# Expert weights in runs of two neighbouring rows per partition, with the gather and the turns read at a step of two

**Profiler page.** The page is one execution under the profiler, slowest core; times in us unless marked ns, Lnnn a source line. Parts: engine busy times, 40 slices in busy tenths (PEclk is TensorE's granted clock), DMA queues, the critical chain, the costliest instruction groups (busy, mean ns, idle before and its releaser), DMA issues.

```text
span 938.2 us, 14412 instructions
## 1 busy us (share of the span) xinstructions
PE 873.0 (93%) x5098; PEld 564.5 (60%) x5099; DVE 393.0 (42%) x818; ACT 285.3 (30%) x586; POOL 45.1 (5%) x52
## 2 busy tenths in 40 slices
PE   5799999998999999989999999999999999999994
PEld 3798679996799998754344434444443444344432
DVE  6666455536666676553203230322132123212234
ACT  3354324645554554212121211222121212121210
POOL 2402010000010000400000000000000000000000
PEclk9999999999889999999999999999999999999998
DMA  8944212442004447948999999997899999999911
GB/s 272 325 179 180 104 77 109 158 183 89 0 1 180 180 179 308 365 135 331 376 387 391 404 385 390 400 400 293 344 381 395 399 391 385 400 400 392 386 61 45
DMA packets 73757, 252.35 MB, mean 269 GB/s; under 512 B 6817, under 2 KB 14066, under 8 KB 73730
## 3 DMA queue, kind: packets, MB, share of 16 engines
q1 hardware_dynamic: 71376, 249.72, 69.4%
q10 hardware_dynamic: 2354, 2.30, 0.8%
HBM read 250.95 MB, written 1.05 MB: 269 GB/s over the span
## 4 chain that ended last, share of the span: by engine, by line
PE 52%; DVE 5%; issue 1%; ACT 0%; DVEq 0%
PE ps L1785 36%; PE ps L1754 7%; PE ps L1747 6%; DVE gate L1430 2%; PE ps L1800 2%; DVE xg L1329 1%; PE ps L1724 0%; PE ps L1813 0%; DVE rt L1341 0%; DVE stats L1264 0%; DVE acc L1471 0%; DVE acc L1467 0%; PE ps L1483 0%; PE ps L1716 0%; DVE acc L1461 0%
## 5 line engine op out<-in xcount | busy, mean ns | idle before, releaser
L1785 PE MATMUL ps<-raw,xg 128*64 128x512 f32 x640 | 140.5, 593 | 7.4 <-DVE xg L1329 7.4
L1517 PE MATMUL ps<-hi_h,whi 128*128 128x256 f32 (+1 forms) x448 | 130.0, 290 | 8.5 <-DVE wlo L941 7.6
L1519 PE MATMUL ps<-hi_h,wlo 128*128 128x256 f32 (+1 forms) x448 | 129.0, 288 | 0.0
L1518 PE MATMUL ps<-lo_h,whi 128*128 128x256 f32 (+1 forms) x448 | 128.8, 287 | 0.0
L941 DVE TENSOR_TENSOR wlo<-raw,whi 128x512 fp32r<-128x512 f32 x144 | 100.7, 741 | 48.2 <-ACT whi L656 45.0
L1430 DVE TENSOR_REDUCE gate<-ps 128x512 f32<-128x1024 f32 x16 | 19.6, 1225 | 229.2 <-PE ps L1800 229.2
L1785 PE MATMUL ps<-raw,hid 128*64 128x512 f32 x512 | 113.4, 595 | 0.0
L1785 PEld LDWEIGHTS ps<-raw,xg 128*64 128x64 f32 x640 | 46.8, 137 | 94.2 <-issue 94.2
L1517 PEld LDWEIGHTS ps<-hi_h,whi 128*128 128x128 f32 x448 | 86.1, 192 | 10.5 <-DVE wlo L941 9.2
L656 ACT CAST whi<-raw 128x512 fp32r<-128x512 f32 (+1 forms) x144 | 83.3, 620 | 22.9 <-PE ps L1519 18.8
L1519 PEld LDWEIGHTS ps<-hi_h,wlo 128*128 128x128 f32 x448 | 86.1, 192 | 0.0
(11 more groups left out here) (311 smaller groups left out, 1139.7 us busy)
## 6 DMA issues: line engine op xcount, KB each, us to landing
raw<-in_w_down_e_dram SPq DMA_DIRECT2D x64, 1024.0 KB, 7.9
raw<-in_w_up_e_dram SPq DMA_DIRECT2D x48, 1024.0 KB, 11.1
raw<-in_w_gate_e_dram SPq DMA_DIRECT2D x32, 1024.0 KB, 8.8
gate_x<-in_w_gate_e_dram SPq DMA_DIRECT2D x32, 1024.0 KB, 11.2
raw<-in_w_in_dram SPq DMA_DIRECT2D x28, 1024.0 KB, 9.7
up_x<-in_w_up_e_dram SPq DMA_DIRECT2D x16, 1024.0 KB, 15.6
raw<-in_w_branch_m_dram SPq DMA_DIRECT2D x4, 1024.0 KB, 8.1
raw<-in_w_branch_a_dram SPq DMA_DIRECT2D x4, 1024.0 KB, 8.0
```

The lines of the kernel that those rows point to most:

```text
L1517: mm(o, w1, hi[:, k, c0:c0 + n], start=(k == 0), stop=False)
L1518: mm(o, w1, lo[:, k, c0:c0 + n], start=False, stop=False)
L1519: last = mm(o, w2, hi[:, k, c0:c0 + n], start=False, stop=(k == KB - 1))
L1785: last = mm(ps[r0:r0 + SLOTS, bank0 + c, :], lhs[:, k, :], w[:, k % 2, 512 * c:512 * c + 512], start=(q == 0), stop=(q == 3))
```

**Timings so far.**

| what | value |
|---|---|
| device time, median of 3 executions (lowest to highest) | 936.25 us (934.33 to 941.87) |
| span of the profiled execution | 938.2 us |
| TensorE matmul busy | 873.0 us (93%) |
| TensorE weight load busy | 564.5 us (60%) |
| VectorE busy | 393.0 us (42%) |
| ScalarE busy | 285.3 us (30%) |
| HBM read | 250.95 MB, 269 GB/s over the span |
| DMA packets | 73757, of which 73730 under 8 KB |
| gather: matmuls (L1754) | 544, in 17 gathers |
| down product: matmuls (L1785, `hid`) | 512, in 16 units |
| stretch 480 to 560 us: TensorE busy, DMA share, moved | 77.47 us, 1.01, 390 GB/s |

**Reference program.**

```python
def group_moe(x, w_router, router_bias, w_gate, w_up, w_down):
    ...
    y = jnp.zeros((xt.shape[0], dm), f32)
    for e in range(N_EXPERTS):
        h = jax.nn.silu(xt @ w_gate[e]) * (xt @ w_up[e])
        y = y + combine[:, e:e + 1] * (h @ w_down[e]).astype(f32)
    return y.astype(x.dtype).reshape(bsz, length, dm)
```

**Modification.** Partition p of a quarter now holds rows 2p and 2p + 1 of the 256, which are neighbours in memory (8 KB in one run), in place of rows p and 128 + p. So block k = 2q + j of the stationary operand must hold the channels 256q + 2i + j (i = 0 to 127): the gather reads `h1`, and the two turns read `gsb` and `usb`, at a step of two elements. The fetch of every expert weight, both static and by register, is rewritten in this way; the branch weights keep `rows_of`.

```diff
+    def first_rows(w, q):
+
+        return w[256 * q:256 * q + 256, :].rearrange("(p j) c -> p (j c)", p=P)
+
+    def flat(tile):
+        return tile.rearrange("p j c -> p (j c)")
+
+    def paired(rows, k):
+
+        q, j = divmod(k, 2)
+        return rows.rearrange("p (a i b) -> p a b i", b=2, i=P)[:, q, j, :]
...
-                    sp.dma_start(gate_x[:, 2 * q:2 * q + 2, :], rows_of(w_gate[0, 1], q)).then_inc(gate_x_in[q], 16)
+                    sp.dma_start(flat(gate_x[:, 2 * q:2 * q + 2, :]), first_rows(w_gate[0, 1], q)).then_inc(gate_x_in[q], 16)
...
         def expert_rows(w, e, q):
-            return w[0, bass.ds(e, 1), 256 * q:256 * q + 256, :].rearrange("e (j p) c -> p (e j) c", p=P)
+            return w[0, bass.ds(e, 1), 256 * q:256 * q + 256, :].rearrange("e (p j) c -> p (e j c)", p=P)
...
-                    sp.dma_start(gate_x[:, 2 * q:2 * q + 2, :], expert_rows(w_gate, e, q)).then_inc(gate_x_in[q], 16)
+                    sp.dma_start(flat(gate_x[:, 2 * q:2 * q + 2, :]), expert_rows(w_gate, e, q)).then_inc(gate_x_in[q], 16)
...
-                    last = mm(ps[:, k // 4, P * (k % 4):P * (k % 4) + P], h1[:, t, P * k:P * k + P],
+                    last = mm(ps[:, k // 4, P * (k % 4):P * (k % 4) + P], paired(h1[:, t, :], k),
                               pick[:, t, :], start=(t == 0), stop=(t == 1))
...
-                last = pe.transpose(ps[:, 4 + k // 4, P * (k % 4):P * (k % 4) + P], gsb[:, P * k:P * k + P], ident[:])
+                last = pe.transpose(ps[:, 4 + k // 4, P * (k % 4):P * (k % 4) + P], paired(gsb[:], k), ident[:])
...
-                last = pe.transpose(ps[:, 6 + k // 4, P * (k % 4):P * (k % 4) + P], usb[:, P * k:P * k + P], ident[:])
+                last = pe.transpose(ps[:, 6 + k // 4, P * (k % 4):P * (k % 4) + P], paired(usb[:], k), ident[:])
```

More of the change, by code:

```diff
@@ L463, in _ @@
                 for q in range(4):
-                    sp.dma_start(gate_x[:, 2 * q:2 * q + 2, :], rows_of(w_gate[0, 1], q)).then_inc(gate_x_in[q], 16)
+                    sp.dma_start(flat(gate_x[:, 2 * q:2 * q + 2, :]), first_rows(w_gate[0, 1], q)).then_inc(gate_x_in[q], 16)
             sp.wait_ge(s.lo_ready, PIECES * done)
             for q in range(4):
-                sp.dma_start(raw_quarter(ESLOT[j], q), rows_of(w[0, 0], q)).then_inc(raw_in[ESLOT[j]][q], 16)
+                sp.dma_start(flat(raw_quarter(ESLOT[j], q)), first_rows(w[0, 0], q)).then_inc(raw_in[ESLOT[j]][q], 16)
         for q, (read, n) in enumerate(((s.pieces_used, OUT_BASE + PIECES + NBUF), (s.logit_done, 1))):
             sp.wait_ge(read, n)
-            sp.dma_start(up_x[q][:], rows_of(w_up[0, 1], q)).then_inc(up_x_in[q], 16)
+            sp.dma_start(flat(up_x[q][:]), first_rows(w_up[0, 1], q)).then_inc(up_x_in[q], 16)
         sp.wait_ge(s.units_ready, 1)
         def expert_rows(w, e, q):
-            return w[0, bass.ds(e, 1), 256 * q:256 * q + 256, :].rearrange("e (j p) c -> p (e j) c", p=P)
+            return w[0, bass.ds(e, 1), 256 * q:256 * q + 256, :].rearrange("e (p j) c -> p (e j c)", p=P)
         def last_block(e):
@@ L485, in fetch_gate @@
                 if odd:
-                    sp.dma_start(gate_x[:, 2 * q:2 * q + 2, :], expert_rows(w_gate, e, q)).then_inc(gate_x_in[q], 16)
+                    sp.dma_start(flat(gate_x[:, 2 * q:2 * q + 2, :]), expert_rows(w_gate, e, q)).then_inc(gate_x_in[q], 16)
                 else:
-                    sp.dma_start(raw_quarter(ESLOT[0], q), expert_rows(w_gate, e, q)).then_inc(raw_in[ESLOT[0]][q], 16)
+                    sp.dma_start(flat(raw_quarter(ESLOT[0], q)), expert_rows(w_gate, e, q)).then_inc(raw_in[ESLOT[0]][q], 16)
         def fetch_rest(e, odd):
@@ L498, in fetch_rest @@
                     if odd:
-                        sp.dma_start(up_x[q][:], expert_rows(w_up, e, q)).then_inc(up_x_in[q], 16)
+                        sp.dma_start(flat(up_x[q][:]), expert_rows(w_up, e, q)).then_inc(up_x_in[q], 16)
                     else:
-                        sp.dma_start(raw_quarter(ESLOT[1], q), expert_rows(w_up, e, q)).then_inc(raw_in[ESLOT[1]][q], 16)
+                        sp.dma_start(flat(raw_quarter(ESLOT[1], q)), expert_rows(w_up, e, q)).then_inc(raw_in[ESLOT[1]][q], 16)
             last = last_block(e - 1)
@@ L504, in fetch_rest @@
                 sp.wait_ge(s.up_used, last * 4 + (q + 1))
-                sp.dma_start(raw_quarter(ESLOT[1], q), expert_rows(w_up, e, q)).then_inc(raw_in[ESLOT[1]][q], 16)
+                sp.dma_start(flat(raw_quarter(ESLOT[1], q)), expert_rows(w_up, e, q)).then_inc(raw_in[ESLOT[1]][q], 16)
             for q in range(4):
                 sp.wait_ge(s.down_used, last * 4 + (q + 1))
-                sp.dma_start(raw_quarter(ESLOT[2], q), expert_rows(w_down, e, q)).then_inc(raw_in[ESLOT[2]][q], 16)
+                sp.dma_start(flat(raw_quarter(ESLOT[2], q)), expert_rows(w_down, e, q)).then_inc(raw_in[ESLOT[2]][q], 16)
         fetch_gate(2, False)
```

**Predicted.** The prediction took TensorE to set the pace, with the fetches waiting for buffers. Its sum was 936 + 0 (transfers) + 0 (strided reads at the same rate) = 936 us, range 931 to 943.

**Outcome.** Change in run time: +0.58%.

The kernel became slower by about half a per cent: 942.95 us (median of 20 executions, 938.61 to 946.82) against 937.39 us (20 executions, 934.25 to 941.87). The ratio is 1.0058, 95% interval 1.0043 to 1.0074, so between 4.0 and 6.9 us of 937.39.

What follows compares the result with a forecast made beforehand.

Steps and rivals of the forecast that it cites:

- these terms: TensorE's strided reads: 3.65 us of loads in a 3.84 us gather, two turns of 1.09 us each; claimed to stay unchanged.
- strongest way to a slower kernel: Strided weight load takes twice as long: 62 us in gathers, 27 us in turns, about 1,025 us; one chance in ten.
- off the path: Expert-weight transfers, half as many runs, each twice as long: sooner landings only stand longer in buffers, 0 us of the sum.
- a change of within 1%: Whole kernel's time: chance 0.77, against 0.10 for faster and 0.13 for slower by over 1%.

**Why the prediction was wrong, though its range held the time.**

**The cause.** The kernel is slower because TensorE's weight load takes longer when it reads float32 at a step of two elements. With that read alone, and the transfers left as they were, the kernel took 942.74 us against 937.13 us (ratio 1.0051, 1.0029 to 1.0074), and a unit 32.26 us, as in the changed kernel; before it was 31.93 us. With the 8 KB runs alone, and contiguous reads, it took 938.61 us (ratio 1.0006, 0.9988 to 1.0024) and the unit 31.93 us. With contiguous reads that start one element off it took 938.17 us (ratio 1.0013, 0.9992 to 1.0033).

**The step that failed.** The prediction put the strided reads at no cost: "if the load takes one column at the same rate with a step of 8 bytes, these terms stay too", and the sum was 936 + 0. The load does not keep its rate. A load in the gather takes 120 ns in place of 114, which makes the gather 4.04 us in place of 3.84; a turn takes 1.23 us in place of 1.09. Of the two turns of a unit only one stretch counts: the scatter waits for VectorE's reduction of what the first turn wrote, and the second turn runs beside this reduction and ends just before it. That is 0.20 + 0.13 = 0.33 us per unit, and 5.3 us in 16 units.

**What pointed to it.** The prediction said that no load in the rows of before had a step, so that the profile could not settle the price, and then entered zero in the sum. It also saw that the gather is bound by its loads (3.65 us of loads in 3.84 us), so any price above zero would show in full. With the only unmeasured term on the critical path, with nothing to gain on the other side, the likeliest sign was slower, if only by a little.

**The rival.** The prediction's strongest way to a slower kernel was a strided load that takes twice as long, at one chance in ten and about 1,025 us. Its mechanism was the right one, its size was not: it reckoned with 62 us for the gathers and 27 us for both turns of every unit. Measured were 5% on a load of the gather, and about 0.13 us for one turn of two. Twice as long is what a load of the gather takes at a step of four (236 ns), and that kernel took 1023.26 us; that this is so near to 1,025 is luck, since there the turns cost no more than with a step of two, while the product behind the gather lost 1.6 to 1.7 us in each of 14 units, with the granted clock at a mean of 0.72 where this was read.

**The transfers.** That they lie off the path was right. They got cheaper: with the 8 KB runs alone their share of the DMA engines' span was 67.0%, before 69.4%, and a quarter of the down weights landed in 7.2 us, not 7.8. The SyncE queue then waited longer for buffers (the wait for the up buffer grew from 101.3 to 117.6 us) and TensorE saw nothing of it.

**The page that was cited.** The Trainium skill, page "SBUF — State Buffer", section "Door 1: The DMA port swizzle", lets a step of up to four fp32 elements be free. The same note also asks for at least two accesses to each 16-byte line, which a step of two still gives and a step of four does not. The trace does not agree with the first rule for TensorE's weight load: a step of two costs 6 ns on 114 in the gather and about 22 ns on 107 in the turns, and a step of four doubles the time of a load in the gather. That the large price comes only at a step of four agrees with the second rule in the gather, but not in the turns, where a step of four costs what a step of two costs.

**The size.** The range of 931 to 943 us held the measured 942.95 us by 0.05 us, and a change of within 1% was given the largest chance. That the range held is luck: it came from the spread of the three times of before and not from a price of the step. The forecast of no change was wrong, since even the lower end of the ratio's interval, 1.0043, lies clear of 1.

**What to carry to other kernels.**

When a layout change for transfers is paid for with a strided operand of a compute engine, first look whether the engine waits for the transfers at all: where the queue waits for the engine, as here, the transfers' gain is worth nothing, and any price of the stride on the path is lost time. A term on the critical path that no row can price should not be entered as zero; say which sign it can have. Price stretches by the distance between starts, and look at what releases the next step, so that a stretch that runs beside another engine's work (here the second of two turns, beside VectorE's reduction) is not counted twice.

**What the runs showed of the hardware.**

- A contiguous float32 weight load does not care for its start: one element off, gather and turns keep 3.84 and 1.09 us.
- TensorE's float32 weight load takes longer at a step, and the price differs by the kind of use. In the gather's products one load takes 114, 120 and 236 ns (group time by count) at steps of one, two and four, all at a granted clock of 1.00. In the transposes eight loads take 0.86, 1.04 and 1.04 us. Why the transposes do not pay for the step of four was not tried and stays open.
- At a step of four the granted clock fell behind the long gather in a stretch that was read: 7.73 us of gather at 1.00, then 6 us of products at 0.72. Behind an equally long gather before it the clock stayed at 1.00, so the gather's length alone does not decide it; what does was not tried. With a step of two the product behind the 4.04 us gather kept its 13.95 us, at 1.00.
